# Even and odd heads processed as pairs in every attention of a six-block model on one core

**Profile.** How to read it: one execution, slowest core, us unless ns; L and a number is a source line. 1 busy time by engine, 2 the same in 40 slices (tenths; PEclk the granted TensorE clock), 3 DMA queues, 4 the chain that set the end, 5 groups by cost and what they waited for, 6 DMA issues and landing times.

```text
span 3836.1 us, 45460 instructions
## 1 busy us (share of the span) xinstructions
PE 3514.8 (92%) x16179; PEld 2716.8 (71%) x16179; DVE 2245.1 (59%) x3073; ACT 1109.7 (29%) x1795; POOL 1424.5 (37%) x694
## 2 busy tenths in 40 slices
PE   6999999899999999999989999877689898999898
PEld 5888766678887788876668888665556565766676
DVE  5443497774433544368776443579774568476763
ACT  1222233422222322233332222321233432333322
POOL 3444453344444444454334444321122122321342
PEclk9999999999999999999999999998799889999899
DMA  3333321133332332332123333342322112221221
GB/s 97 96 88 95 97 74 45 54 89 96 93 90 82 99 98 86 100 89 60 39 73 92 98 89 97 84 108 62 104 56 66 33 40 59 59 39 46 79 83 55
DMA packets 623131, 296.41 MB, mean 77 GB/s; under 512 B 96941, under 2 KB 618798, under 8 KB 622990
## 3 DMA queue, kind: packets, MB, share of 16 engines
q1 hardware_dynamic: 620734, 289.69, 27.2%
q0 software_dynamic: 1360, 2.63, 0.2%
q10 hardware_dynamic: 896, 2.23, 0.2%
HBM read 287.65 MB, written 6.84 MB: 77 GB/s over the span
## 4 chain that ended last, share of the span: by engine, by line
PE 70%; DVE 16%; issue 7%; POOL 3%; ACT 3%; DMA 0%; DVEq 0%; SPq 0%; ACTq 0%; POOLq 0%
PE ps L328 22%; PE ps L319 21%; PE ps L320 21%; PE ps L1008 2%; POOL WL L257 2%; POOL YP L1597 1%; DVE Y L1564 1%; PE ps L976 1%; DVE SS L421 1%; PE ps L997 1%; DVE T L2468 1%; PE ps L1080 1%; PE ps L489 0%; DVE UL L743 0%; DVE UL L412 0%
## 5 line engine op out<-in xcount | busy, mean ns | idle before, releaser
L257 POOL TENSOR_TENSOR WL<-RAW,WH 128x1024 fp32r<-128x1024 f32 (+4 forms) x606 | 1317.1, 2174 | 2290.0 <-ACT WH L279 2289.8
L319 PE MATMUL ps<-UH,WH 128*128 128x512 f32 x3056 | 1244.4, 407 | 105.1 <-DVE UL L743 34.1
L320 PE MATMUL ps<-UL,WH 128*128 128x512 f32 x3056 | 1216.4, 398 | 0.0
L279 ACT ACTIVATE WH<-RAW 128x1024 fp32r<-128x1024 f32 (+4 forms) x605 | 570.9, 944 | 1322.5 <-PE ps L328 1296.6
L328 PE MATMUL ps<-UH,WL 128*128 128x512 f32 x3056 | 776.9, 396 | 11.1 <-POOL WL L257 11.1
L319 PEld LDWEIGHTS ps<-UH,WH 128*128 128x128 f32 x3056 | 589.4, 193 | 276.7 <-issue 52.2
L320 PEld LDWEIGHTS ps<-UL,WH 128*128 128x128 f32 x3056 | 588.5, 193 | 128.8 <-issue 6.2
L328 PEld LDWEIGHTS ps<-UH,WL 128*128 128x128 f32 x3056 | 574.1, 189 | 144.8 <-POOL WL L257 13.6
L1470 DVE TENSOR_TENSOR T<-ps,R 128x512 f32<-128x512 f32 x88 | 60.9, 692 | 392.7 <-PE ps L328 392.7
L319 PE MATMUL ps<-HH,WH 128*128 128x512 f32 x704 | 279.2, 397 | 0.0
L320 PE MATMUL ps<-HL,WH 128*128 128x512 f32 x704 | 276.9, 393 | 0.0
(11 more groups left out here) (433 smaller groups left out, 3855.2 us busy)
## 6 DMA issues: line engine op xcount, KB each, us to landing
RAW<-w_ff_in SPq DMA_DIRECT2D x176, 512.0 KB, 3.8
RAW<-w_in SPq DMA_DIRECT2D x72, 512.0 KB, 3.9
RAW<-w_ff_out SPq DMA_DIRECT2D x64, 384.0 KB, 3.5
RAW<-w_ff_out SPq DMA_DIRECT2D x64, 320.0 KB, 3.2
RAW<-d_w_in SPq DMA_DIRECT2D x24, 512.0 KB, 3.8
RAW<-b_w_in SPq DMA_DIRECT2D x17, 512.0 KB, 3.8
RAW<-w_out SPq DMA_DIRECT2D x16, 512.0 KB, 4.1
RAW<-w_ple_gate SPq DMA_DIRECT2D x16, 512.0 KB, 4.0
```

The source lines that it names most:

```text
L257: e.tensor_tensor(m.WL[:, s, 0:k, :], m.RAW[:, r, 0:k, :], m.WH[:, s, 0:k, :].bitcast(F32), ALU.subtract).then_inc(m.low_ready.sem, 1)
L279: e.activation(m.WH[:, s, 0:k, :], m.RAW[:, r, 0:k, :], ACT.Copy).then_inc(m.high_ready.sem, 1)
L319: e.matmul(out, m.WH[:, s, c, 0:t.cols], H[:, k0 + c, :], start=(x == 0 and c == 0), stop=False)
L320: e.matmul(out, m.WH[:, s, c, 0:t.cols], L[:, k0 + c, :], start=False, stop=False)
```

**Timings so far.**

| What | Value |
| --- | --- |
| time, median of 3 runs | 3837.37 us (3836.8 to 3838.28) |
| the profiled execution's own time, its span | 3837.92 us, 3836.1 us |
| PE busy | 3514.8 us (92%) |
| PEld busy (weight loads, overlap PE) | 2716.8 us (71%) |
| DVE busy | 2245.1 us (59%) |
| ACT busy | 1109.7 us (29%) |
| POOL busy | 1424.5 us (37%) |
| mean granted TensorE clock | 0.962 |
| chain that ended last | PE 70%, DVE 16%, issue 7% |

**Task.**

```python
def forgetting_attention(q, k, v, f_logit):
    ...
        sc = jnp.einsum('bhqd,bhkd->bhqk', qh[:, :, qs:qe], kh[:, :, :qe]).astype(jnp.float32) * scale
        sc = sc + (c[:, :, qs:qe, None] - c[:, :, None, :qe])
        causal = jnp.arange(qs, qe)[:, None] >= jnp.arange(qe)[None, :]
        sc = jnp.where(causal[None, None], sc, -jnp.inf)
        pr = jax.nn.softmax(sc, axis=-1).astype(vh.dtype)
        outs.append(jnp.einsum('bhqk,bhkd->bhqd', pr, vh[:, :, :qe]))
...
def sliding_window_attention(q, k, v, sinks, rel_bias):
    ...
    s = jnp.einsum('bnqhgd,bnkhd->bnhgqk', qb, kb).astype(jnp.float32) * (HEAD_DIM ** -0.5)
    ...
    p = jax.nn.softmax(jnp.concatenate([s, sink], axis=-1), axis=-1)[..., :-1]
    o = jnp.einsum('bnhgqk,bnkhd->bnqhgd', p.astype(v.dtype), vb)
...
def mla_branch(h, w_in, q_norm, kv_norm, w_uq, w_ukv, w_out):
    ...
    o = causal_block_attention(q, k, kv[..., MLA_NOPE:])
    return (o.reshape(bsz, L, MLA_WIDTH) * jax.nn.silu(z)) @ w_out
```

**Modification.** Every attention takes pairs of heads: blocks 2s and 2s+1 are the same query positions of an even and an odd head. The scores of both are issued one behind the other, then both decays, then both masks; the values' matmuls alternate between the two heads, block of keys by block of keys. A step of each engine is a pair, the lag is two pairs instead of three blocks, and the paces of the woven products are set in pairs. The scores of a pair wait until the exponentials (in the sliding-window attention, the maxima) of both blocks of the pair before are done. The sliding-window attention's vector and scalar steps are paired in the same manner (left out below). In the latent attention the first four tiles change their order.

```diff
@@ -953,8 +953,7 @@
 
 
 
-
-    LAG = 3
+    LAG = 2
 
     def __init__(self, m, buf, heads, q, k, v, out, add=None, mask=None, blocks=lambda n: n + 1, needs=()):
         super().__init__(m)
@@ -962,105 +961,136 @@
         self.q, self.k, self.v, self.out, self.add, self.mask = q, k, v, out, add, mask
         self.blocks, self.needs = blocks, list(needs)
         self.n = heads * TT
+        self.pairs = self.n // 2
         self.b = m.scored.reserve(self.n)
         assert self.b % 2 == 0
         self.h0 = m.head_out.reserve(heads)
         self.t0 = m.tiles
 
-    def score(self, e, h, n, x):
+    def block(self, x):
+
+        s, p = divmod(x, 2)
+        return 2 * (s // TT) + p, s % TT
+
+    def scores(self, e, s):
         m = self.m
-        if self.b + x > 1:
-            e.wait_ge(m.exped.sem, self.b + x - 1)
-        kk = self.blocks(n) * P
-        out = m.ps[:, 2 + x % 2, 0:kk]
-        e.matmul(out, self.q(h, n), self.k(h, n), start=True, stop=False)
+        if self.b + 2 * s > 0:
+            e.wait_ge(m.exped.sem, self.b + 2 * s)
+        both = [(2 * s + p,) + self.block(2 * s + p) for p in range(2)]
+        out = lambda x, n: m.ps[:, 2 + x % 2, 0:self.blocks(n) * P]
+        for x, h, n in both:
+            e.matmul(out(x, n), self.q(h, n), self.k(h, n), start=True, stop=False)
         if self.add is not None:
-            w, row = self.add(h, n)
-            e.matmul(out, w, row, start=False, stop=False)
-        return e.matmul(m.ps[:, 2 + x % 2, kk - P:kk], m.IDENTB[:], self.mask, start=False, stop=True)
+            for x, h, n in both:
+                w, row = self.add(h, n)
+                e.matmul(out(x, n), w, row, start=False, stop=False)
+        for x, h, n in both:
+            kk = self.blocks(n) * P
+            e.matmul(m.ps[:, 2 + x % 2, kk - P:kk], m.IDENTB[:], self.mask, start=False, stop=True).then_inc(m.scored.sem, 1)
 
     def tensor(self, e):
         m, lag = self.m, self.LAG
         for sem, value in self.needs:
             e.wait_ge(sem, value)
         m.wait_tiles(e, self.t0)
-        for x in range(self.n + lag + 1):
-            if x < self.n:
-                self.score(e, *divmod(x, TT), x).then_inc(m.scored.sem, 1)
-            if lag <= x < self.n + lag:
-                a = x - lag
-                h, n = divmod(a, TT)
-                e.wait_ge(m.normed.sem, self.b + a + 1)
-                if self.b + a > 1:
-                    e.wait_ge(m.turned.sem, self.b + a - 1)
-                for j in range(self.blocks(n)):
-                    mm = e.transpose(m.ps[:, 4 + a % 2, j * P:(j + 1) * P], self.buf.S[:, a % 4, j * P:(j + 1) * P], m.IDENT[:])
-                mm.then_inc(m.flipped.sem, 1)
-            if x >= lag + 1:
-                a = x - lag - 1
-                h, n = divmod(a, TT)
-                e.wait_ge(m.turned.sem, self.b + a + 1)
-                if n == 0 and self.h0 + h > 1:
-                    e.wait_ge(m.head_out.sem, self.h0 + h - 1)
-                p0 = HD * (h % 2)
+        for s in range(self.pairs + lag + 1):
+            if s < self.pairs:
+                self.scores(e, s)
+            if lag <= s < self.pairs + lag:
+                for a in (2 * (s - lag), 2 * (s - lag) + 1):
+                    h, n = self.block(a)
+                    e.wait_ge(m.normed.sem, self.b + a + 1)
+                    if self.b + a > 1:
+                        e.wait_ge(m.turned.sem, self.b + a - 1)
+                    for j in range(self.blocks(n)):
+                        mm = e.transpose(m.ps[:, 4 + a % 2, j * P:(j + 1) * P], self.buf.S[:, a % 4, j * P:(j + 1) * P], m.IDENT[:])
+                    mm.then_inc(m.flipped.sem, 1)
+            if s >= lag + 1:
+                a = 2 * (s - lag - 1)
+                e.wait_ge(m.turned.sem, self.b + a + 2)
+                h, n = self.block(a)
+                if n == 0 and self.h0 + h > 0:
+                    e.wait_ge(m.head_out.sem, self.h0 + h)
                 nb = self.blocks(n)
                 for j in range(nb):
-                    mm = e.matmul(m.ps[p0:p0 + HD, 6 + h % 2, n * P:(n + 1) * P], self.v(h, n, j),
-                                  self.buf.PT[:, a % 2, j * P:(j + 1) * P], start=(j == 0), stop=(j == nb - 1))
-                mm.then_inc(m.valued.sem, 1)
+                    for p in range(2):
+                        mm = e.matmul(m.ps[HD * p:HD * p + HD, 6 + p, n * P:(n + 1) * P], self.v(h + p, n, j),
+                                      self.buf.PT[:, p, j * P:(j + 1) * P], start=(j == 0), stop=(j == nb - 1))
+                        if j == nb - 1:
+                            mm.then_inc(m.valued.sem, 1)
             yield
 
     def vector(self, e):
         m, v, B = self.m, self.m.vec, self.buf
-        for x in range(self.n + self.LAG + 2):
-            if x < self.n:
-                kk = self.blocks(x % TT) * P
-                c = x % 4
-                e.wait_ge(m.scored.sem, self.b + x + 1)
-                e.tensor_reduce(B.NM[:, c:c + 1], m.ps[:, 2 + x % 2, 0:kk], AX.X, ALU.max,
-                                negate=True).then_inc(*v.gives(m.maxed.sem, self.b + x + 1))
-            if 1 <= x <= self.n:
-                a = x - 1
-                r = a % 4
-                kk = self.blocks(a % TT) * P
-                e.wait_ge(m.exped.sem, self.b + a + 1)
-                e.reciprocal(B.RI[:, r:r + 1], B.RS[:, r:r + 1]).then_inc(*v.next())
-                e.wait_ge(*v.last)
-                e.tensor_scalar(B.S[:, r, 0:kk], B.S[:, r, 0:kk], B.RI[:, r:r + 1], None,
-                                ALU.mult).then_inc(*v.gives(m.normed.sem, self.b + a + 1))
-            a = x - self.LAG - 2
-            if a >= 0 and a % TT == TT - 1:
-                h = a // TT
-                e.wait_ge(m.valued.sem, self.b + a + 1)
-                p0 = HD * (h % 2)
-                self.freed = (m.head_out.sem, self.h0 + h + 1)
-                self.out(self, e, h, m.ps[p0:p0 + HD, 6 + h % 2, :], p0)
+        for s in range(self.pairs + self.LAG + 2):
+            if s < self.pairs:
+                for x in (2 * s, 2 * s + 1):
+                    kk = self.blocks(s % TT) * P
+                    c = x % 4
+                    e.wait_ge(m.scored.sem, self.b + x + 1)
+                    e.tensor_reduce(B.NM[:, c:c + 1], m.ps[:, 2 + x % 2, 0:kk], AX.X, ALU.max,
+                                    negate=True).then_inc(*v.gives(m.maxed.sem, self.b + x + 1))
+            if 1 <= s <= self.pairs:
+                inverse = []
+                for a in (2 * s - 2, 2 * s - 1):
+                    r = a % 4
+                    e.wait_ge(m.exped.sem, self.b + a + 1)
+                    e.reciprocal(B.RI[:, r:r + 1], B.RS[:, r:r + 1]).then_inc(*v.next())
+                    inverse.append(v.last)
+                for a in (2 * s - 2, 2 * s - 1):
+                    r = a % 4
+                    kk = self.blocks((s - 1) % TT) * P
+                    e.wait_ge(*inverse[a % 2])
+                    e.tensor_scalar(B.S[:, r, 0:kk], B.S[:, r, 0:kk], B.RI[:, r:r + 1], None,
+                                    ALU.mult).then_inc(*v.gives(m.normed.sem, self.b + a + 1))
+            self.heads_out(e, s - self.LAG - 2)
             yield
         e.wait_ge(*v.last)
 
+    def heads_out(self, e, s):
+
+        m = self.m
+        if s < 0 or s % TT != TT - 1:
+            return
+        for a in (2 * s, 2 * s + 1):
+            h, p0 = self.block(a)[0], HD * (a % 2)
+            e.wait_ge(m.valued.sem, self.b + a + 1)
+            self.freed = (m.head_out.sem, self.h0 + h + 1)
+            self.out(self, e, h, m.ps[p0:p0 + HD, 6 + h % 2, :], p0)
+
...
     def scalar(self, e):
         m, B = self.m, self.buf
-        for x in range(self.n + self.LAG):
-            if x < self.n:
-                kk = self.blocks(x % TT) * P
-                c = x % 4
-                e.wait_ge(m.maxed.sem, self.b + x + 1)
-                self.values(e, *divmod(x, TT), x)
-                if x > 3:
-                    e.wait_ge(m.flipped.sem, self.b + x - 3)
-                e.activation(B.S[:, c, 0:kk], m.ps[:, 2 + x % 2, 0:kk], ACT.Exp, bias=B.NM[:, c:c + 1],
-                             accum_out=B.RS[:, c:c + 1]).then_inc(m.exped.sem, 1)
-            if x >= self.LAG:
-                a = x - self.LAG
-                kk = self.blocks(a % TT) * P
-                e.wait_ge(m.flipped.sem, self.b + a + 1)
-                if self.b + a > 1:
-                    e.wait_ge(m.valued.sem, self.b + a - 1)
-                e.activation(B.PT[:, a % 2, 0:kk], m.ps[:, 4 + a % 2, 0:kk], ACT.Copy).then_inc(m.turned.sem, 1)
+        for s in range(self.pairs + self.LAG):
+            if s < self.pairs:
+                for x in (2 * s, 2 * s + 1):
+                    kk = self.blocks(s % TT) * P
+                    c = x % 4
+                    e.wait_ge(m.maxed.sem, self.b + x + 1)
+                    self.values(e, *self.block(x), x)
+                    if x > 3:
```

(112 more changed lines are left out.)

**Effect.** The kernel needs nearly the same time, 0.27% less.

The changed kernel takes 3827.52 us (median of 8 runs, 3824.26 to 3830.3) beside 3838.16 us for the kernel before (median of 8). The ratio is 0.9973, 95% interval 0.9963 to 0.9982: faster by 0.27%, some 11 us, where 40 us were forecast. The time lies inside the stated range of 3772 to 3832 us, but the gain is a quarter of the one forecast.

A forecast was written before the change was run, and what follows sets the result against it. TensorE was taken to bound the attentions; 38 us from values and 17 us from scores made 55 us less on TensorE, about 40 us of it arriving. Predicted 3797 us, 8 times in 10 between 3772 and 3832.

The forecast's parts named there:

- TensorE sets the pace in the attentions: Layer 1's attention: TensorE busy 213 of 230 us, VectorE 189, so a microsecond saved on TensorE counts until another takes over.
- 40 of 55: Attentions: of 55 us less on TensorE about 40 us arrive, given VectorE's conv work close behind and coarser waits of pair steps.
- The saving on TensorE, put at 55 us: Attentions: side-by-side value matmuls save 38 us and score matmuls 17 us of TensorE's time, 55 us less.
- 2N+1 slots for 4N: Alternating heads' float32 matmuls: the second instruction of one overlaps only the first of the next, 4N slots becoming about 2N+1.
- The sixteen instructions on 32 columns: Another step's instructions with as long a moving operand, cited as running side by side: 0.67 us, about 0.025 apart.
- The values were put at 38 us: 864 value instructions on half the array's columns hold TensorE for 101 us; alternating heads saves an estimated 38 us.
- The scores were put at 17 us: Forgetting and sliding-window scores, 64 rows, 70 us together: a pair shrinks from four slots to three, an estimated 17 us.
- the coarser steps: Attentions: steps of whole pairs make coarser waits, above all where the rest of a thread runs alone; no separate size.
- slower case: A pair's scores wait for the previous pair's exponentials; some 100 steps stall TensorE over 0.7 us, about 3855 us; slower 0.10.

**Why the prediction had the direction right and the size wrong.**

**The main cause.** The change brought 0.27% (3838 to 3828 us) because a pair of heads fills both value banks of PSUM, so the first values of each next pair wait until VectorE has read both heads. That is 20 waits of 5.7 us, 114 us in all, and in the places looked at some 4 us at the lower clock follow. Meanwhile the matmuls themselves shrank by more than was forecast: TensorE was busy for 100.6 us less. With the two heads of a pair in the two halves of one bank, and the pairs in two banks by turns, the same kernel took 3706 us, 3.5% below the kernel before; these waits were gone. With that wait alone put into the kernel before, it became slower by 81 us. That the time of the change still fell into the forecast's range is luck: a saving that was put too low met a loss that was put far too low.

**TensorE sets the pace in the attentions: right.** The forecast took it that a microsecond saved on TensorE counts there. With the waits out of the way and the side-by-side work of values and scores taken away, TensorE was busy for 86 us more and the time rose by 66 us (3706 to 3772 us), so about three quarters of it arrive. That is close to the forecast's 40 of 55; what it left out is the wait below.

**The saving on TensorE, put at 55 us: too low, by its model.** The forecast let the second instruction of each float32 matmul overlap only the first of the next, hence 2N+1 slots for 4N. In the trace, value work of two heads takes 1.10 us where one took 1.09, and scores of two heads 1.13 us where one took 1.12: nothing of it is serial. The trace of the kernel before had shown it. The sixteen instructions on 32 columns that the forecast cites (line 2226) are issued four in a row for each strip of 32 columns, and they took 0.67 us. Had only the last of a strip overlapped the first of the next, 12 gaps of 0.117 us between 13 starts and a length of 0.27 us would give an estimate of 1.7 us. The values were put at 38 us; kept apart they cost 46 us of time (37 to 55 by the intervals) and 56 us of TensorE's busy time. The scores were put at 17 us for the forgetting and the sliding-window attention together. With only the forgetting attention's scores put one head after the other, the time rose by as much (3706 to 3723 us). That rise holds the decays too, which the forecast left out though they also use half the rows and run side by side (two in 0.80 us, one in 0.79).

**The pace of pairs: missed as a gain.** The forecast counted the coarser steps as a loss only. With values and the forgetting attention's scores kept apart, and with the two value banks by turns, the pairs still ran 64 us faster than the kernel before (3772 against 3836 us). By the profiles TensorE was busy for 45 us less and idle for 21 us less; the value matmuls' waits on ScalarE's copies fell from 49 to 21 us, while others grew. The rest was not taken apart.

**Forty of 55 us arrive: the step that failed.** The forecast let 15 of the 55 us be lost, to VectorE's conv work and the coarser waits of pair steps, and its slower case to the exponentials that a pair's scores wait for. The wait for the exponentials is there, 15 us after the change, but it is not the dear one: the 114 us are waits for VectorE to empty the value banks. The line of the diff that mattered changes a wait for all heads but the last into a wait for all heads (`self.h0 + h - 1` became `self.h0 + h`). The bank of a head stayed the same, 6 for an even and 7 for an odd one, so a pair takes both. The forecast never priced this wait. A price could be had from the kernel before: in the latent attention VectorE needs 1.8 us for one finished head (three operations of 0.7, 0.4 and 0.7 us, of which the first reads PSUM and the kernel frees the bank after the third) and comes to it after its maxima and its scaling, while TensorE's next instruction is the value matmul that waits.

**The lower clock behind a wait: not in the sum.** In the stretch after one of these waits the granted clock was 0.51, and matmuls started 0.43 us apart instead of 0.23, for some 2 us of loss. With the wait alone put into the kernel before, TensorE's busy time rose by 32 us with the same matmuls, some 1.6 us for each of 20 waits. The Trainium skill ("TensorE: Matmul & The Clock Gate", What's actually happening) names these two levels, 1.2 and 2.4 GHz, the lower one after idleness; this trace agrees (0.51 behind 5.9 us without work), with the clock back at 1.00 once TensorE had worked on.

**The slower case** was given as 3855 us by stalls of 0.7 us at each of 100 steps. The stalls came in another shape, 20 of 5.7 us, at the change of heads.

**What to carry to other kernels.**

When two units of work are made neighbours so that they run side by side, count the buffers that both now hold at once: what was double buffered by unit may be single buffered by pair, and the wait is that of a whole step of the engine that empties it. Look too after which operation the buffer is freed. If the two units write to different partitions, they can share a bank, and the buffers still alternate. Read the starts in the timeline, not the durations, to see whether matmuls overlap.

**What the runs showed of the hardware.**

- Matmuls on 64 rows or 64 columns of the array ran at the full double rate when neighbours used the other half (1.13 us for two heads' scores, 1.12 for one's; 1.10 us for two heads' values, 1.09 for one's). The Trainium skill ("TensorEngine Tiling (Array Packing)", Key Properties) says that different tiles can load weights and multiply in parallel; the rows agree. The 96-row scores of the latent attention gained nothing: from the first start of four instructions of 512 columns to the next matmul it took 1.72 us, with two 0.86.
- Two heads could write to two halves of one bank at the same time, at the same rate (12 instructions in 0.88 us, as with two banks). The Trainium skill ("PSUM — Partial Sum Buffer", PSUM bank collisions raise a hardware error) quotes that different column tiles can use one bank at the same time on disjoint partitions; the run with one bank for each pair agrees, and the rate is this run's.
- Neighbours in strict turns were not needed. With eight instructions of one half queued ahead of eight of the other, the sixteen took 1.58 us, against 1.09 in turns and two times 1.09 with the halves kept apart. If a matmul could start only once the one before it had started, just one of each half could overlap: 14 gaps of 0.117 us between 15 starts and a length of 0.27, an estimate of 1.9 us. The Trainium skill ("PSUM — Partial Sum Buffer", Engine vs sequencer instructions) says that matmuls start and complete in program order. The starts in this trace don't fit that (the last of the first eight was the eleventh to start), and neither does the price, 4 us in the time for giving up turns against 46 us for keeping the halves apart; the measurement decides here. How far TensorE looks ahead was not tried.
